# FFN gate and up products of a streaming encoder step: most of them as three single-pass products of split weights and activations

### What is the reference?

```python
x = x + merged @ w_out
h2 = _rmsnorm(x, norm_ffn_g)
x = x + (jax.nn.silu(h2 @ w_ffn_gate) * (h2 @ w_ffn_up)) @ w_ffn_down
# D_MODEL = 1024, FFN_HIDDEN = 2816, 144 rows on each core
```

### What does the change do?

A gate or up job of hidden tile f is done in the new form where f is 2 or more and not a multiple of 4: by that rule of the code 15 of the 22 pairs, 30 jobs. For such a job ScalarE makes a rounded copy of the weight tile (into one of 4 new buffers), VectorE writes the remainder over the raw tile, and TensorE runs 24 fp32r matmuls of 144 columns (high weights times high activations, high times low, low times high) in place of 8 float32 ones. The activations are multiplied by rs2 and split once, ahead of pair 1's gate; results of these jobs are then copied out of PSUM rather than scaled. The other pairs stay as they were.

```diff
+FFN = [(kind_, f_) for f_ in range(FT) for kind_ in ("ffn_gate", "ffn_up")]
+WHOLE_F = 2
+PARTS = [s for s in FFN if s[1] >= WHOLE_F and s[1] % 4]
+HIGHS = 4
+HIGH_AHEAD, LOW_AHEAD = 3, 2
...
             def ffn(step):
                 dst = begin(step)[:, 0:OWN]
+                if step in PARTS:
+                    j = PARTS.index(step)
+                    pe.wait_ge(S("hpair_made"), 2)
+                    pe.wait_ge(S("w_low"), j + 1)
+                    hi, lo = whigh[j % HIGHS], wlow[slot_of(TILE[step][0])]
+                    for k in range(KD):
+                        mm(dst, hi[:, k], hpair[:, k, 0], start=k == 0, stop=False)
+                        mm(dst, hi[:, k], hpair[:, k, 1], start=False, stop=False)
+                        l = mm(dst, lo[:, k], hpair[:, k, 0], start=False, stop=k == KD - 1)
+                    l.then_inc(S("job_done"), 1)
+                    return
...
+            def weights_high(q):
+
+                if q >= len(FFN) or FFN[q] not in PARTS:
+                    return
+                j, n = PARTS.index(FFN[q]), TILE[FFN[q]][0]
+                act.wait_ge(S(f"w_in{slot_of(n)}"), 16 * turn_of(n))
+                if j >= HIGHS:
+                    act.wait_ge(S("job_done"), JOB[PARTS[j - HIGHS]] + 1)
+                ac(whigh[j % HIGHS], wt[slot_of(n)], ACT.Copy).then_inc(S("w_high"), 1)
...
-                elif kind == "ffn_gate":
-                    act.wait_ge(S("gate_scaled"), i + 1)
-                    ac(silu[i % 2], silu[i % 2], ACT.Silu).then_inc(S("silu_made"), 1)
+                elif kind in ("ffn_gate", "ffn_up"):
+                    weights_high(FFN.index(step) + HIGH_AHEAD)
+                    if kind == "ffn_gate":
+                        act.wait_ge(S("gate_scaled"), i + 1)
+                        ac(silu[i % 2], silu[i % 2], ACT.Silu).then_inc(S("silu_made"), 1)
...
+            def split_hidden():
+
+                dve.wait_ge(S("rs2_made"), 1)
+                ch.link(ve.tensor_tensor(merged, h2, rs2.unsqueeze(1).to_broadcast([P, KD, OWN]), ALU.mult))
+                ve.tensor_copy(hpair[:, :, 0], merged).then_inc(S("hpair_made"), 1)
+                dve.wait_ge(S("hpair_made"), 1)
+                low(hpair[:, :, 1], merged, hpair[:, :, 0]).then_inc(S("hpair_made"), 1)
+
+            def weights_low(q):
+
+                if q >= len(FFN) or FFN[q] not in PARTS:
+                    return
+                j, s = PARTS.index(FFN[q]), slot_of(TILE[FFN[q]][0])
+                dve.wait_ge(S("w_high"), j + 1)
+                low(wlow[s], wt[s], whigh[j % HIGHS]).then_inc(S("w_low"), 1)
+
+            def ffn_copy(dst, src, sem):
+
+                ve.tensor_copy(dst, src[:, 0:OWN]).then_inc(S(sem), 1)
...
                 elif kind == "ffn_gate":
-                    src = done(step)
                     if i == 0:
                         dve.wait_ge(S("rs2_made"), 1)
+                    if i == 1:
+                        split_hidden()
+                    weights_low(FFN.index(step) + LOW_AHEAD)
+                    src = done(step)
...
-                    ve.tensor_tensor(silu[i % 2], src[:, 0:OWN], rs2, ALU.mult).then_inc(S("gate_scaled"), 1)
+                    if step in PARTS:
+                        ffn_copy(silu[i % 2], src, "gate_scaled")
+                    else:
+                        ve.tensor_tensor(silu[i % 2], src[:, 0:OWN], rs2, ALU.mult).then_inc(S("gate_scaled"), 1)
                 elif kind == "ffn_up":
+                    weights_low(FFN.index(step) + LOW_AHEAD)
                     src = done(step)
-                    ve.tensor_tensor(hid[:, i], src[:, 0:OWN], rs2, ALU.mult).then_inc(S("up_scaled"), 1)
+                    if step in PARTS:
+                        ffn_copy(hid[:, i], src, "up_scaled")
+                    else:
+                        ve.tensor_tensor(hid[:, i], src[:, 0:OWN], rs2, ALU.mult).then_inc(S("up_scaled"), 1)
```

More of the change, by code:

```diff
@@ L386, in build @@
         wt = [place(W, o).rearrange("p (k c) -> p k c", k=KD) for o in wslots]
+        wlow = [place(W, o, F32R).rearrange("p (k c) -> p k c", k=KD) for o in wslots]
         o = o_x
@@ L416, in build @@
         assert o + 7 * OWN <= o_x + HP * PAST + KD * AW + H * NEAR
+        o = o_x + HP * PAST + KD * AW + H * NEAR
+        hpair = place(KD * 2 * OWN, o, F32R).rearrange("p (k e t) -> p k e t", k=KD, e=2)
+        o += KD * 2 * OWN
+        whigh = [place(W, o + W * e, F32R).rearrange("p (k c) -> p k c", k=KD) for e in range(HIGHS)]
+        assert o + HIGHS * W <= o_kv
         o = o_kv + (LATE - EARLY) * W
```

### What does the profiler show before the change?

One profiled execution on the slowest core, in us unless ns is written; L12 is line 12 of the kernel. 1 busy time (PEld: TensorE's weight loads), 2 busy tenths in 40 slices (PEclk: granted clock), 3 DMA queues, 4 the chain that ended last, 5 costly groups with the idle time before them and its releaser, 6 DMA issues.

```text
span 468.1 us, 7333 instructions; the slowest of 8 cores (459.8 to 468.1 us)
## 1 busy us (share of the span) xinstructions
PE 415.4 (89%) x2873; PEld 379.8 (81%) x2873; DVE 243.3 (52%) x542; ACT 175.8 (38%) x348; POOL 73.4 (16%) x110
## 2 busy tenths in 40 slices
PE   5968992049999999999998899899999999999977
PEld 4957991049799898887787668799999999999977
DVE  3888850053276899599889997353322222220000
ACT  3675340054466886697652323821300000000000
POOL 1473210001112038870110100000000000000000
PEclk9798996559999999999999899999999999999989
DMA  7998244630110370100992499987778888876840
GB/s 201 318 323 286 30 50 49 155 121 0 46 41 11 133 216 14 45 0 1 273 357 96 97 278 169 363 277 233 270 271 262 278 256 280 266 246 196 262 158 15
DMA packets 29843, 81.23 MB, mean 174 GB/s; under 512 B 5625, under 2 KB 11873, under 8 KB 29554
## 3 DMA queue, kind: packets, MB, share of 16 engines
q1 hardware_dynamic: 29810, 80.77, 57.3%
HBM read 77.31 MB, written 2.92 MB: 171 GB/s over the span
## 4 chain that ended last, share of the span: by engine, by line
PE 70%; DMA 19%; DVE 5%; SPq 3%; ACT 1%; issue 1%; DVEq 0%; ACTq 0%
PE ps L807 18%; PE ps L573 15%; PE ps L820 8%; DMA norm_scr<-buf 7%; DMA buf<-in_w_main 5%; DMA buf<-in_x 3%; PE ps L701 3%; PE ps L703 3%; PE ps L702 3%; PE ps L637 3%; PE ps L638 3%; PE ps L639 3%; DMA buf<-in_w_kv 2%; PE ps L672 2%; PE ps L728 1%; DMA out_y<-buf 1%
## 5 line engine op out<-in xcount | busy, mean ns | idle before, releaser
L573 PEld LDWEIGHTS ps<-buf,buf 128*128 128x128 f32 x768 | 101.6, 194 | 17.7 <-issue 8.9
L573 PE MATMUL ps<-buf,buf 128*128 128x144 f32 (+1 forms) x768 | 104.4, 296 | 10.5 <-DMA buf<-in_w_main 5.7
L807 PE MATMUL ps<-buf,buf 128*128 128x144 f32 x704 | 86.6, 286 | 0.0
L807 PEld LDWEIGHTS ps<-buf,buf 128*128 128x128 f32 x704 | 86.4, 190 | 0.0
L820 PE MATMUL ps<-buf,buf 128*128 128x144 f32 x352 | 45.2, 293 | 2.6 <-DVE buf L1431 2.6
L820 PEld LDWEIGHTS ps<-buf,buf 128*128 128x128 f32 x352 | 44.9, 196 | 2.8 <-issue 2.8
L1197 DVE TENSOR_SCALAR_CACHE_REDUCE buf<-buf,buf 128x1024 uint8<-128x1024 f32 (+1 forms) x34 | 43.4, 1277 | 1.0
L637 PE MATMUL ps<-buf,buf 128*128 128x346 f32 (+1 forms) x120 | 42.1, 351 | 1.9 <-DVE buf L1094 1.9
L638 PE MATMUL ps<-buf,buf 128*128 128x346 f32 (+1 forms) x120 | 39.6, 330 | 0.0
L639 PE MATMUL ps<-buf,buf 128*128 128x346 f32 (+1 forms) x120 | 39.6, 330 | 0.0
L974 ACT ACTIVATE buf<-buf,buf 16x1040 uint8<-16x1040 f32 x32 | 36.8, 1151 | 3.5 <-DVE buf L1228 3.2
(11 more groups left out here) (170 smaller groups left out, 588.9 us busy)
## 6 DMA issues: line engine op xcount, KB each, us to landing
buf<-in_w_main SPq DMA_DIRECT2D x92, 512.0 KB, 5.2
buf<-in_w_down SPq DMA_DIRECT2D x16, 512.0 KB, 4.7
buf<-in_w_kv SPq DMA_DIRECT2D x9, 512.0 KB, 12.2
buf<-in_x SPq DMA_DIRECT2D x8, 520.0 KB, 11.7
buf<-in_w_down SPq DMA_DIRECT2D x8, 384.0 KB, 5.4
buf<-in_cache_k SPq DMA_DIRECT2D x1, 2048.0 KB, 19.6
buf<-in_cache_v SPq DMA_DIRECT2D x1, 2048.0 KB, 10.8
bias_scr<-buf SPq DMA_DIRECT2D x1, 1536.0 KB
```

What stands on the lines that cost most here:

```text
L573: l = mm(dst, w[:, k0 + k], v, start=k == 0, stop=k == len(src) - 1)
L807: l = mm(dst, tile(step)[:, k], h2[:, k], start=k == 0, stop=k == KD - 1)
```

### What were the times without the change?

| what | value |
|---|---|
| median of 3 executions | 468.41 us (467.78 to 471.73) |
| the profiled execution, slowest core | span 468.1 us |
| spans of the 8 cores in it | 459.8 to 468.1 us |
| mean granted TensorE clock, cores | 0.949 to 0.966 |
| busy over the span: PE, PEld, DVE, ACT, POOL | 415.4, 379.8, 243.3, 175.8, 73.4 us |
| window 345 to 360 us: PE, PEld, DVE, ACT busy | 15.00, 15.00, 3.69, 1.29 us |
| same window: granted clock, DMA share | 1.00, 0.82 (267 GB/s) |
| idle of PE in front of the gate and up matmuls (L807) | 0.0 us |

### Faster or slower?

New time over old: 1.0709, so slower.

| | before | after |
|---|---|---|
| median | 469.46 us (467.78 to 471.73, 4 runs) | 503.27 us (501.6 to 506.57, 4 runs) |
| ratio, 95% interval | | 1.0709 (1.065 to 1.0769) |
| profiled execution, slowest core | span 468.1 us | span 504.8 us (core 5) |
| spans of the 8 cores | 459.8 to 468.1 us | 487.5 to 504.8 us |
| first gate product to first down product | 86.5 us (core 0) | 110.0 us (core 0), 121.4 us (core 5) |

The kernel is 7% slower, 33.8 us between the medians. The last row is the difference of two start times in the traces: on core 0 331.6 to 418.1 us before and 327.6 to 437.6 us after, on core 5 332.8 to 454.2 us after. Before, that stage takes 86.4 to 86.5 us on all eight cores.

The account below looks back on a forecast made before the run. TensorE alone was taken to set the gate and up stage's time: 468.4 us, plus 28.8 us for the 30 split jobs, plus 1.3 us for splitting the activations, made 498.5 us; predicted 498 us, range 481 to 506.

Parts of the forecast that it names:

- The bound: Gate and up stage: TensorE alone sets the time; VectorE's and ScalarE's work hides behind 2.93 us a job, DMA does not bind.
- The mechanism: Split products: 60 ns of streaming can't hide loading 128 weight columns, about 107 ns; a job takes 0.96 us more.
- The size of that term: Split jobs: 122 ns between starts, 2.93 us a job, 28.8 us more over 30 jobs.
- the groups of 128-column transposes: Transposes: 9 groups of 8 in 10.3 us, latency near 0.29 us, leave about 122 ns between starts; streaming would ask 53.
- The load time that the prediction had derived itself: Weight loads: 0.19 us against 110 ns for 32 columns, 80 ns for 96 more, so 128 columns take about 107 ns.
- The time it gave for loads at 107 ns: Alternative case for the split products: loads at 107 ns without a gap would give a kernel of 489 us.
- The one split of the activations: Ahead of pair 1's results: three passes of about 1.1 us may hold TensorE up once for some 1 to 2 us.
- A fall of the clock: Split products: a clock that falls because TensorE streams only half the time would give far more than the sum.
- The remainder of a weight tile: Split jobs: VectorE's remainder costs about 1.0 us a job, with its copies under 1.6 us, hidden behind 2.93 us.

### Why was the prediction right?

The direction and the mechanism were right. The figure of 498 us was close partly by luck: one term of the sum was 7 us too large, and one of 11 us was missing.

**The bound.** It said that TensorE alone sets the time of the stage and that all else hides. It does: with all of ScalarE's and VectorE's side work kept and only the products left whole, the kernel took 1.0049 times the time before (0.9981 to 1.0118), and the one wait it added in the stage was 1.7 us.

**The mechanism, and the main cause.** It said that a single-pass product of 144 columns streams in 60 ns but can't start before its 128 columns of weights are loaded, so that the 24 such products of a job cost more than its 16 float32 records at 123 ns. This is the main cause of the slowdown (starts 112 ns apart, 2.68 us a job against 1.97 us, 21.4 us over the 30 jobs), and it is shown from both sides: half the columns of activations left the starts 111 ns apart, and half the columns of weights brought them to 68 ns. Letting the two products of the high weights share one load (16 loads a job in place of 24, one of the products left out of the sum) brought the whole kernel to 471.3 us, 1.0016 times before (0.9982 to 1.005). The Trainium skill, page "TensorE: Matmul & The Clock Gate", section "LDWEIGHTS (loading the stationary operand)", has a load take its columns divided by 1.2 in ns. By that rule 128 columns would take an estimated 107 ns and 64 columns 53 ns; the starts 111 to 112 ns apart agree with it.

**The size of that term.** It took 122 ns between starts, inferred from the groups of 128-column transposes earlier in the kernel, and 28.8 us in all. Measured at full clock it is 112 ns: 30 x (24 x 0.1118 - 1.97) = 21.4 us. With 30 jobs split, but begun one pair later, the stage took 108.0 us instead of 86.5 us, the 21.5 us by themselves. The step that failed is the reading of the transposes, as a mean over nine groups of 8 that were not alike. Three of them in the trace of the kernel before (start us, us):

```profile
251.46 1.04 PE L748 MATMUL ps<-buf,buf 128*128 128x128 f32 x8
259.36 1.94 PE L748 MATMUL ps<-buf,buf 128*128 128x128 f32 x8 [3.18 <-issue]
267.54 1.04 PE L748 MATMUL ps<-buf,buf 128*128 128x128 f32 x8
```

Eight of the nine groups took 1.03 to 1.09 us. The one at 259.36 us followed 3.18 us of idle time and took 1.94 us, at a granted clock of 0.50 (third number from the end):

```profile
260.00:262.00 2.00, 2.00 (x15) 1.67 (x15) 1.93 (x8) 1.30 (x3) 0.00 (x0) 0.50 0.58 98
```

A group of 1.04 us less a record of 0.27 us leaves 110 ns for each of its 7 steps, so the same row, with that group left out, gives the measured distance. The load time that the prediction had derived itself, 107 ns from loads of 32 and 128 columns, was within 5 ns. The time it gave for loads at 107 ns, 489 us, is a slip: its own terms make 468.4 + 30 x (24 x 0.107 - 1.97) + 1.3 = 487.6 us. The kernel without a fall of the clock, its split begun one pair later, took 490.8 us.

**The one split of the activations.** Forecast as 1 to 2 us of idle time of TensorE, 1.3 us in the sum; it was 1.7 us on each core, ahead of the first split product.

**What the sum left out.** A fall of the clock was named as a danger and priced at far more than the sum, and left out of it. It happened, and was smaller. On five of the eight cores the granted clock went from 1.00 (2.4 GHz) to 0.50 (1.2 GHz) 0.6 to 1.9 us after the first split product, which followed 1.7 us of idle time. Starts then came every 213 ns, and the clock came back after 20 to 24 us. Core 5 took 121.4 us for the stage, core 0, undisturbed, 110.0 us: 11.4 us. As the slowest core is the metric, this counts in full: 21.4 + 1.7 + 11.4 = 34.5 us, beside 33.8 us between the medians. So 498 us was within 6 us of the measured 503.3 us partly because a term 7 us too large stood in for one of 11.4 us that was missing.

**What made the clock fall.** With products of 144 columns, neither half alone did it. The same split products without the idle time ahead kept 1.00 on all cores (490.8 us, 1.0436 times before, 1.0328 to 1.0544). The same idle time followed by float32 products kept 1.00 in the stage too. Both together made it fall on five cores; three others had the same 1.7 us and the same products and kept 1.00, and what decided between them is not shown. With the first two products on one load, the same idle time was followed by a fall on one core of eight only. With 72 columns, starts still 111 ns apart, the clock fell on all cores again and again (552.8 us), and all but the first of these falls came with no idle time in front, so for such thin products the products alone were enough to bring it down again. Each of these rests on one profile of eight cores.

**VectorE.** The remainder of a weight tile took 1.22 us, not 1.0 us, and still hid behind 2.68 us a job. The 1.0 us was the mean of a row that mixes five shapes; its nine full tiles of 128x1024 took 1,223 ns each before the change as well.

### What carries over to other kernels?

Splitting a float32 product into three single-pass ones pays only if each weight load has enough columns behind it: here products of 72 and of 144 columns alike, each with a load of 128 columns of its own, came no closer than 111 to 112 ns, so three of them (335 ns) lost to a float32 product (246 ns), and the form in which two of the three share a load only drew level (243 ns), before the addition that it would still need. Count loads, not passes, and read the distance between starts, since a 100% busy TensorE looked the same at 73 and at 134 records in 15 us. Before a rate is taken from the mean of several groups, look at each group and at its granted clock: one group of nine at half clock made 110 ns look like 122. Avoid idle time of TensorE right before a stretch of short products: after one gap of 1.7 us the slowest core lost 11.4 us, and with the split begun one pair later both the gap and the loss were gone.

### What was not expected of the hardware?

- Starts that the weight load sets slow down with the granted clock: 111 to 112 ns apart at 1.00, they were 213 ns apart at 0.50, with 144 columns and with 72.
- Halving the streamed columns of 720 products made the kernel slower, 552.8 us against 503.3 us, since the clock of the stage swung between 0.50 and 1.00 on every core, after the first fall without any idle time of TensorE.
- Single-pass products that stream longer than their load takes don't run at their streaming time either: 160 ns for 346 columns that stream in 144 ns, and 68 ns for 144 columns (60 ns) with a 64-column load. A product of 288 and one of 144 columns together took 243 ns, where they stream in 180 ns.
- The Trainium skill, page "TensorE: Matmul & The Clock Gate", section "Back-to-back issue gap", says that the spacing in a stream of load and matmul pairs is set by both, and gives about 81 ns for 128 columns. The first half agrees with these runs; the figure doesn't carry over to the fp32r products here, which had 112 ns for 144 columns.
